# Chunked attention in layer 1: one projection visit per step, and one transpose round for both heads of a short step

### What does this kernel compute?

```python
def mixer_c(h, j, W, cache):
    q, k, v = jnp.split(h @ W['w_in_c'][j], 3, axis=-1)   # 1056 x 1024 by 1024 x 3072
    ...
    # prompt: each chunk of 64 frames sees itself and 8 chunks before it
    out = band_attention_prompt(q, k, v, NPREV_C, bias_fn, None)
    # sample: 32 frames see 512 cached keys and themselves
    out = attend(q, k_all, v_all, bias_fn(q_pos, k_pos), None, None)
    return out @ W['w_out_c'][j], (new_k, new_v)

def attend(q, k, v, bias, valid, sinks):
    s = jnp.einsum('bqhgd,bkhd->bhgqk', q, k) * (d ** -0.5) + bias
    p = jax.nn.softmax(s, axis=-1)
    o = jnp.einsum('bhgqk,bkhd->bqhgd', p, v)
```

### What does the change do?

Each visit now lies whole in one step of layer 1: two thirds ahead of the value products and one behind or between the turns (at p = 0 one ahead and two among the rounds that turn the cache and the values). For p = 0 to 3, where a head has at most four blocks, both heads are turned in one round into the eight slots and copied by one instruction; later steps keep a round for each head with a third between them. In layer 0 all modulation products of a step go ahead of the turns. The amount of projection work is the same.

```diff
--- before.py
+++ after.py
@@ -349,7 +349,7 @@
 
         STEPS_A = 4 * (NBLK + 1)
         STEPS_C = (H_C // 2) * (NBLK + 1)
-        ROUNDS = ["cache", "v0", "v1", (0, 0), (0, 1), (1, 0), (1, 1), "k"] + [(p, e) for p in range(2, NBLK + 1) for e in range(2)]
+        ROUNDS = ["cache", "v0", "v1", 0, 1, "k", 2, 3] + [(p, e) for p in range(4, NBLK + 1) for e in range(2)]
 
         def step_of(kind, it, p):
             return (NBLK + 1) * it + p + (0 if kind == "A" else STEPS_A)
@@ -361,7 +361,7 @@
             return 4 + STEPS_A + len(ROUNDS) * hp + ROUNDS.index(what)
 
 
-        FILL_C = [(1, 3), (2, 2), (2, 1), (2, 1), (2, 1), (2, 1), (2, 1), (1, 1), (1, 1)]
+        FILL_C = [(1, 2)] + [(2, 1)] * NBLK
 
         def thirds(p):
             first = sum(a + b for a, b in FILL_C[:p])
@@ -905,14 +905,12 @@
                 t, p = n // 9, n % 9
                 pe.wait_ge(evac_act, 3 * t + CREDIT + plan["qa"][2] + (2 if t == 0 else (128 * p + qrows(p) - 1) // TW) + 1)
                 score_step("A", t, p, q_a[t % 2], k_a, cache_akt)
-                first, *more = halves(n)
-                ada_half(first)
+                for i in halves(n):
+                    ada_half(i)
                 if n:
                     turns_a(n - 1)
                 if t < 3:
                     qa_third(t + 1, p)
-                for i in more:
-                    ada_half(i)
                 if n:
                     values_a(n - 1)
             turns_a(STEPS_A - 1)
@@ -1067,10 +1065,19 @@
                 pe.wait_ge(t_read, turn_c(hp, (p, e)))
                 turn_step("C", p, e, probs[:, e], 0).then_inc(t_done, 1)
 
+            def turns_both(hp, p):
+
+                n = step_of("C", hp, p)
+                pe.wait_ge(t_read, turn_c(hp, p))
+                for e in range(2):
+                    pe.wait_ge(p_scaled, 2 * n + e + 1)
+                    last = turn_step("C", p, e, probs[:, e], 4 * e)
+                last.then_inc(t_done, 1)
+
             def values_c(hp, p):
 
                 par = hp % 2
-                pe.wait_ge(t_read, turn_c(hp, (p, 1)) + 1)
+                pe.wait_ge(t_read, turn_c(hp, p if p < 4 else (p, 1)) + 1)
                 if p == NBLK:
                     pe.wait_ge(cv_in[par], ck_count(hp, par))
                 value_step("C", hp, p, v_tok, cache_v[par])
@@ -1104,12 +1111,15 @@
                         fill(between[1])
                         pe.wait_ge(t_read, turn_c(hp, "v1"))
                         att_round([(s, v_c[par][:, 128 * b:128 * b + qrows(b)], 128, qrows(b)) for s, b in enumerate(range(5, 9))])
-                        between = between[2:]
-                    turns_c(hp, p, 0)
-                    fill(between[0])
-                    turns_c(hp, p, 1)
+                    if p >= 4:
+                        turns_c(hp, p, 0)
+                        fill(between[0])
+                        turns_c(hp, p, 1)
+                    else:
+                        turns_both(hp, p)
+                        if p:
+                            fill(between[0])
                     if p == 1:
-                        fill(between[1])
                         pe.wait_ge(t_read, turn_c(hp, "k"))
                         att_round([(s, k_c[par][:, 128 * b:128 * b + qrows(b)], 128, qrows(b)) for s, b in enumerate(range(4, 9))])
             values_c(H_C // 2 - 1, NBLK)
@@ -1470,6 +1480,12 @@
                 qkv_step(0, 0, f, f % 3)
             act.wait_ge(spilled, 64)
 
+            def turned_both(hp, p):
+
+                act.wait_ge(t_done, turn_c(hp, p) + 1)
+                both = tps[:, 0:8, :].rearrange("p (e s) c -> p e s c", e=2)
+                A(probs_t[:, :, 0:p + 1, :], both[:, :, 0:p + 1, :], ACT.Copy).then_inc(t_read, 1)
+
             def turned_c(hp, p, e):
 
                 m, kb = qrows(p), key_blocks("C", p)
@@ -1488,8 +1504,8 @@
                         qkv_step(hp + 1, 1 - par, i // 3, 0)
 
                 for p in range(NBLK + 1):
-                    for e in range(2):
-                        exp_step("C", hp, p, e, probs[:, e])
+                    exp_step("C", hp, p, 0, probs[:, 0])
+                    exp_step("C", hp, p, 1, probs[:, 1])
                     before, between = thirds(p)
                     for i in before:
                         fill(i)
@@ -1508,12 +1524,15 @@
                         act.wait_ge(t_done, turn_c(hp, "v1") + 1)
                         A(v_tok[:, 5:8, :], tps[:, 0:3, :], ACT.Copy)
                         A(v_tok[0:TS, 8, :], tps[0:TS, 3, :], ACT.Copy).then_inc(t_read, 1)
-                        between = between[2:]
-                    turned_c(hp, p, 0)
-                    fill(between[0])
-                    turned_c(hp, p, 1)
+                    if p >= 4:
+                        turned_c(hp, p, 0)
+                        fill(between[0])
+                        turned_c(hp, p, 1)
+                    else:
+                        turned_both(hp, p)
+                        if p:
+                            fill(between[0])
                     if p == 1:
-                        fill(between[1])
                         act.wait_ge(t_done, turn_c(hp, "k") + 1)
                         A(k_out[:, 0:4, :], tps[:, 0:4, :], ACT.Copy)
                         A(k_out[0:TS, 4, :], tps[0:TS, 4, :], ACT.Copy).then_inc(t_read, 1)
```

### Where does the old version spend its time?

The page is one execution under the profiler, slowest core; times in us unless marked ns, Lnnn a source line. Parts: engine busy times, 40 slices in busy tenths (PEclk is TensorE's granted clock), DMA queues, the critical chain, the costliest instruction groups (busy, mean ns, idle before and its releaser), DMA issues.

```text
span 3311.5 us, 50884 instructions
## 1 busy us (share of the span) xinstructions
PE 2935.9 (89%) x18897; PEld 2724.6 (82%) x18897; DVE 1220.1 (37%) x2553; ACT 1035.0 (31%) x2131; POOL 156.7 (5%) x182
## 2 busy tenths in 40 slices
PE   5998888889499999999948989887858999999996
PEld 3766777779499999999947777775858999999996
DVE  3344433322723232332573333333253222232336
ACT  4444333332421212112344444444324111122123
POOL 2000000000200000000030000000010000000000
PEclk7998788779699999999969999997978999999998
DMA  9574143131011111111121111110200111111111
GB/s 298 179 244 146 26 28 17 18 75 49 7 41 54 40 49 35 54 38 54 42 83 43 49 54 41 54 41 20 78 26 26 41 55 37 53 38 48 53 32 65
DMA packets 279670, 201.51 MB, mean 61 GB/s; under 512 B 25932, under 2 KB 270356, under 8 KB 279156
## 3 DMA queue, kind: packets, MB, share of 16 engines
q1 hardware_dynamic: 271748, 166.31, 18.8%
q0 software_dynamic: 7792, 33.43, 2.9%
HBM read 181.49 MB, written 23.44 MB: 62 GB/s over the span
## 4 chain that ended last, share of the span: by engine, by line
PE 79%; DVE 9%; ACT 6%; issue 3%; DMA 2%; DVEq 2%; POOL 1%; SPq 0%; ACTq 0%; POOLq 0%
PE psum L683 22%; PE psum L684 21%; PE psum L685 21%; PE psum L833 3%; PE psum L824 3%; ACT probs L1213 2%; PE psum L846 2%; DVE x L1655 2%; DMA w_raw<-in_w_in_ab 1%; DVE norm_buf L1612 1%; DVE w_lo L1546 1%; ACT w_hi L1143 1%; DVE probs L1694 1%; PE psum L775 1%; DVE diag L1603 1%
## 5 line engine op out<-in xcount | busy, mean ns | idle before, releaser
L683 PE MATMUL psum<-h_hi,w_hi 128*128 128x352 f32 x3240 | 1082.2, 334 | 68.3 <-ACT k_c L1460 27.3
L685 PE MATMUL psum<-h_hi,w_lo 128*128 128x352 f32 x3240 | 1053.1, 325 | 8.1 <-issue 8.1
L684 PE MATMUL psum<-h_lo,w_hi 128*128 128x352 f32 x3240 | 1053.3, 325 | 4.1 <-issue 4.1
L683 PEld LDWEIGHTS psum<-h_hi,w_hi 128*128 128x128 f32 x3240 | 620.2, 191 | 103.3 <-ACT k_c L1460 33.3
L684 PEld LDWEIGHTS psum<-h_lo,w_hi 128*128 128x128 f32 x3240 | 621.9, 192 | 4.4 <-issue 4.4
L685 PEld LDWEIGHTS psum<-h_hi,w_lo 128*128 128x128 f32 x3240 | 619.4, 191 | 4.1 <-issue 4.1
L1546 DVE TENSOR_TENSOR w_lo<-w_raw,w_hi 128x1024 fp32r<-128x1024 f32 x231 | 282.3, 1225 | 680.0 <-ACT w_hi L1143 680.0
L1143 ACT ACTIVATE w_hi<-w_raw 128x1024 fp32r<-128x1024 f32 x231 | 242.3, 1052 | 351.8 <-PE psum L685 342.2
L683 PE MATMUL psum<-ff_hi,w_hi 128*128 128x352 f32 x1056 | 342.7, 324 | 3.6 <-DVE w_lo L1546 3.6
L684 PE MATMUL psum<-ff_lo,w_hi 128*128 128x352 f32 x1056 | 342.1, 324 | 0.0
L685 PE MATMUL psum<-ff_hi,w_lo 128*128 128x352 f32 x1056 | 342.1, 324 | 0.0
(11 more groups left out here) (314 smaller groups left out, 3252.8 us busy)
## 6 DMA issues: line engine op xcount, KB each, us to landing
ada_m<-in_w_ada SPq DMA_DIRECT2D x40, 1024.0 KB, 5.5
w_raw<-in_w_ffn_gate SPq DMA_DIRECT2D x88, 192.0 KB
w_raw<-in_w_ffn_up SPq DMA_DIRECT2D x88, 192.0 KB
w_raw<-in_w_ffn_down SPq DMA_DIRECT2D x112, 128.0 KB
w_raw<-in_w_in_c SPq DMA_DIRECT2D x48, 192.0 KB
x<-x_spill POOLq DMA_DIRECT2D x2, 4224.0 KB, 14.5
ada_s<-in_w_ada SPq DMA_DIRECT2D x8, 1024.0 KB, 11.8
w_raw<-in_w_ffn_down SPq DMA_DIRECT2D x128, 64.0 KB
```

What stands on the lines that cost most here:

```text
L683: nc.tensor.matmul(out, w_hi[:, slot, k], hi[:, k, c], start=(k == 0), stop=False)
L684: nc.tensor.matmul(out, w_hi[:, slot, k], lo[:, k, c], start=False, stop=False)
L685: last = nc.tensor.matmul(out, w_lo[:, slot, k], hi[:, k, c], start=False, stop=(k == kt - 1))
```

### How fast was the old version?

| what | before |
|---|---|
| median time of 3 runs | 3306.58 us (3304.17 to 3314.16) |
| the profiled execution: time, span | 3313.44 us, 3311.5 us |
| TensorE matmuls busy over the span | 2935.9 us (89%) |
| VectorE, ScalarE busy over the span | 1220.1 us (37%), 1035.0 us (31%) |
| a full pair of layer 1, 2054 to 2130 us: length, PE busy | 76.00 us, 67.73 us |
| the last pair, 2283 to 2342 us: length, PE busy, granted clock | 59.00 us, 41.30 us, 0.70 |
| layer 0, window attention, 215 to 260 us: length, PE busy | 45.00 us, 44.73 us |
| its end, 260 to 312 us: length, PE busy | 52.00 us, 42.70 us |

### What did the forecast say?

The prediction took TensorE to bound the kernel in layer 1. It summed 43 us at the seams less 7 in short steps less 2 in layer 0 to about 34 us saved, giving 3272 us, 8 times in 10 between 3254 and 3290.

### What happened to the run time?

New time over old: 0.9844, so faster.

The changed kernel takes 3257.45 us (median of four runs, 3249.28 to 3259.16) against 3305.53 us for the kernel before in the same comparison: ratio 0.9844, interval 0.982 to 0.9868, so by the ratio 51.6 us faster (43.6 to 59.5). The forecast was 3272 us; the time lies at the low edge of its range, and the saving is about half as large again as the 34 us of the sum. The profiled execution took 3255.75 us.

A forecast was written before the change was run, and what follows sets the result against it.

The forecast's parts named there:

- the 34 us of the sum: Whole kernel: predicted saving, 43 us less 7 in short steps less 2 in layer 0, for a time of 3272 us.
- the 52 us: Layer 1: waits of each next visit's first weight load for copies out of bank 0, 52.3 us over seven pairs.
- A wait for one thing, the copy out of bank 0, is most of the idle time of a pair: Layer 1, full pair: TensorE busy 67.73 of 76.00 us, most of the other 8 us waiting for that copy.
- Counted by the idle time of the matmuls it is about 43 us, not the 52 us of the weight loads: Layer 1, seams between visits: about 43 us saved, four fifths of the weight loads' 52 us.
- The probabilities stay hidden in full steps: Layer 1, full steps: turns come 5.4 us after the scores began, probabilities need about 4.0 us, so no wait.
- One us a pair comes back in short steps: Layer 1, short steps: waiting for the second head and a later weight split cost 1 us a pair, 7 us.
- The last pair gains nothing: Layer 1, last pair: it has no visits, so no saving there.
- Layer 0 loses 0 to 5 us: Layer 0: products ahead relieve the turns but uncover the last nine steps' value products, 0 to 5 us lost.
- The strongest way to end slower: Both layers: later turns lengthen the chain through ScalarE, 0.6 us lost in each of some 100 steps, about 3320 us.

### Why the predicted saving came out too small

The main cause of the 52 us is the seam between two projection visits in layer 1. A visit projects 352 frames in three parts, the thirds, and all visits accumulate in one PSUM bank. Before, the seam lay inside the two thirds that go ahead of the value products, and ScalarE came to the copy that frees the bank only behind both exponentials of the step. With the new deal of thirds alone a pair of heads took 67.36 us instead of 75.09, and the kernel 0.9862 of its time (0.9826 to 0.9898). Moving only ScalarE's copy between the two exponentials cut a full step's stall from 1.42 to 0.61 us and took 17.5 us off, with TensorE's program untouched: that is the mechanism itself.

The prediction had this mechanism right; what failed are the sizes in its sum, 43 us at the seams less 7 in the short steps less 2 in layer 0, with nothing in the last pair. The runs and traces show 54 at the seams, 6.3 gained in the short steps, 10.9 lost in layer 0 and 3.7 gained in the last pair. Had the loss in layer 0 not been larger than allowed, the saving would have been further from the 34 us; that it came no further off is luck.

Point by point:

- "A wait for one thing, the copy out of bank 0, is most of the idle time of a pair": right. The idle rows of one pair before make 8.3 us, 6.05 of them at the seams, and after the change no idle time stands before a projection matmul of a pair.
- "Counted by the idle time of the matmuls it is about 43 us, not the 52 us of the weight loads": the first step that failed. The idle time was read rightly, 42.3 us over layer 1, but it was not the price: the new deal alone took 7.73 us off a pair, 54 us over the seven that have visits. (This rests on the pairs in the traces; the whole times of that kernel, 33.6 to 57.4 us faster, do not tell 43 from 54.) The rows of one stall before:

```profile
1956.22 0.32 PE L685 MATMUL psum<-h_hi,w_lo 128*128 128x352 f32 x1
...
1957.96 0.19 PEld L683 LDWEIGHTS psum<-h_hi,w_hi 128*128 128x128 f32 x1 [1.70 <-ACT v_c L1460]
1957.96 0.43 PE L683 MATMUL psum<-h_hi,w_hi 128*128 128x352 f32 x1 [1.42 <-ACT v_c L1460]
...
1958.23 0.33 PE L684 MATMUL psum<-h_lo,w_hi 128*128 128x352 f32 x1
```

A row's idle time counts from the end that the profile gives the last matmul. Matmuls that follow one another start 0.16 us apart and are shown as 0.32 us long, so 0.16 us of this stall hides under the last record, and the matmul behind it needs 0.27 us to its successor instead of 0.16: 1.42 us idle is 1.69 us lost. The weight load's wait, 1.70 us, was the better price. At five seams a pair the hidden 0.27 us make 1.35 us, most of the 1.56 us by which PE's busy time fell with the deal alone, the matmuls unchanged. The Trainium skill, "Perfetto Trace Analysis", section "Tensor Engine Instruction (MATMUL, LD_WEIGHTS)", says that a matmul's end in the profile is estimated from the instruction and not observed. This trace cannot show how the ends are made, but records of 0.32 us that start 0.16 us apart fit it.

- "The probabilities stay hidden in full steps": right. Turns came 1.7 us earlier and waited for nothing in the step shown, though the probabilities were ready only 0.36 us ahead of them, because the weight split lay ahead of that step's minimum.
- "One us a pair comes back in short steps": wrong in sign. The common round did wait for the second head at p = 3, 0.59 us. But two older waits of the turns for VectorE went with the deal, 0.97 us at p = 2 and 0.44 us at p = 5 in one pair; in both steps a weight split of 1.2 us stood on VectorE ahead of the reciprocals. And merging the rounds shortened the pair by 0.90 us on top of the deal, 6.3 us over seven pairs. (The whole times of the deal with and without it are 18.7 us apart. Of the 24.8 us between their two profiled executions 14.1 lie ahead of layer 1, where the programs do not differ, and 7.6 in layer 1.) Without the new deal the merging gave 0.21 us a pair and 0.9985 of the time (0.9959 to 1.0011): it repairs two waits that the deal itself opens, at p = 0 and p = 1, where no third is left to lie behind a turn.
- "The last pair gains nothing": it gained 3.7 us in the two traces (65.61 to 61.92), at a granted clock of 0.71 before and 0.75 after; soon after its start it falls to the lower of the two clock levels. The other traces separate the parts in some measure. At a granted clock of 0.78 it took 62.81 us with the deal alone and 61.69 with the merged rounds besides, so merging is worth about 1.1 us there. With the old deal it took 65.61 us at 0.71 and, with the merged rounds, 59.36 at 0.83, so the rest seems to go with the clock; why the clock differed is open.
- "Layer 0 loses 0 to 5 us": the sign was right, the size too small. Alone, the part made the kernel 1.0033 times as long (1.0013 to 1.0052), 10.9 us. The prediction saw the value products' wait for ScalarE's copy (4.8 us in the trace) but not that the products, now next to each other, run into VectorE's copies of the ones before (8.4 us more).

Put together, 54 us at the seams, 6.3 from merging and 3.7 in the last pair, all from the traces, less 10.9 from the runs of layer 0's part make 53 us; the ratio gives 51.6. With layer 0 put back, the rest of the change took 0.9804 of the time (0.9775 to 0.9832), the fastest of the kernels here.

The strongest way to end slower, a longer chain from the turns through ScalarE to the next exponential in every step, did not come. In layer 1 ScalarE was busy for 33.96 of a pair's 66.46 us; the loss in layer 0 came by the other waits named above.

### What carries over to other kernels?

Where work that fills gaps accumulates in a single buffer, lay its seams where the engine that empties the buffer is idle, and price a stall of TensorE by start to start or by the weight load's wait, not by the idle time between matmul records. Look at the emptying engine's own order first: moving one copy there was a third of the gain for a few lines. And test each part of a compound change alone: here one part took back 11 us of what the others gave, and another was worth something only together with the first.

### What was not expected of the hardware?

That a stall makes TensorE's busy time longer: the same matmuls of a pair show 66.83 us with the seams and 65.27 us with the new deal alone. The first projection matmul behind a wait shows 0.43 us and those that follow 0.32 us, with half of each covered by the next; the first one behind the scores shows 0.43 us too, without a wait. A busy share thus hides part of the very waits that one looks for beside it.
